# A hybrid attention layer: scores with queries on partitions and a kept row maximum, and a reordered projection and feed-forward

### What does this kernel compute?

```python
def layer(x):                                   # x: (8, 8192, 1024) float32
    h = rmsnorm(x, g_attn)
    qa, ka, va, qb, kb, vb = split(h @ w_in + b_in)   # 8+2+2 heads (A), 8+8+8 heads (B), 64 wide
    oa = banded_attention(rope(qa), rope(ka), va, n_back=127, sinks=sinks)
    # B: three branches (window, dilation) = (128,1), (512,4), (2048,16), bias by distance;
    # each gives o and lse = m + log(denom), merged per position by softmax(lse)
    ob = sum(softmax(stack(lses))[..., None] * stack(outs))
    mixed = concat([rmsnorm(oa, g_out_a), rmsnorm(ob, g_out_b)])
    x = x + mixed @ w_o
    h = rmsnorm(x, g_ffn)
    x = x + (silu(h @ w_gate) * (h @ w_up)) @ w_down  # 1024 -> 2816 -> 1024
    return rmsnorm(x, g_final)

def banded_attention(q, k, v, n_back, bias=None, sinks=None):
    # per block of 128 queries: 128 keys before it and its own 128
    s = q * 64 ** -0.5 @ kw.T (+ bias); s = where(mask, s, -inf)
    m = max(s, axis=-1); m = maximum(m, sinks)        # with sinks
    p = exp(s - m); denom = sum(p) (+ exp(sinks - m))
    return p @ vw / denom, m + log(denom)
```

### What does the change do?

The projection and attention now share one block of buffers. The projection has 22 groups for each T (rotary halves laid out so that no head is projected twice), three PSUM banks, and the next tile's normalisation and transposes placed between the groups; all casting of the weights of later stages is on GpSimd, one job at every fourth group. In attention a job is four units of one head (512 jobs for 1024 before): queries lie on partitions, against all 128 rows of a zero-padded query tile; VectorE adds the mask and takes the negated row minimum of the negated scores in one instruction for each unit, ScalarE takes the exponential with that as bias, TensorE transposes the probabilities, VectorE copies them, and they are the stationary operand against the values. Branches of group B are stored apart with their maxima and joined 512 rows at a time, the minima on VectorE and the rest on GpSimd, while attention goes on. Attention's work on all engines starts after the projection (INTERLEAVED is False). The FFN weights Wo, Wg and Wu are loaded at the start of attention. The feed-forward stage reads finished head outputs; the final norm's pieces of one pair go between the groups of the next, and the front's pieces start at the fifth group.

```diff
-    def phase_a():
+    def mixer():
...
+        def pe_group(T, l):
+            g = NG * T + l
+            h = hT[T % 2]
+            if l == 0:
+                pe.wait_ge(s_hT, 4 * T + 4)
+            if g >= NMM:
+                pe.wait_ge(*mm_free(g - NMM))
+            for k in range(8):
+                if l < 14:
+                    ins = pe.matmul(mm[g % NMM][:, :], lhsT=Wp[:, k, l * 128:(l + 1) * 128], rhs=h[:, k, :],
+                                    start=(k == 0), stop=(k == 7))
+                else:
+                    tt, part = divmod(l - 14, 2)
+                    c0, n = ((1920, 512), (1792, 128))[part]
+                    ins = pe.matmul(mm[g % NMM][:, 0:n], lhsT=h[:, k, tt * 128:(tt + 1) * 128],
+                                    rhs=Wp[:, k, c0:c0 + n], start=(k == 0), stop=(k == 7))
+            ins.then_inc(s_mm, 1)
...
+        def pool_wjob(ji):
+            src, ncol, dst, gt, k = wjobs[ji]
+            i = ji % 2
+            pool.wait_ge(d_wst[i], 16 * (ji // 2 + 1))
+            if ji >= 2:
+                pool.wait_ge(d_wbo[i], 16 * (ji // 2))
+            if gt is not None:
+                pool.tensor_scalar(out=wbo[i][:, 0:ncol], in0=wst[i][:, 0:ncol], scalar1=gt[:, k:k + 1], scalar2=None,
+                                   op0=ALU.mult).then_inc(s_wc, 1)
+            else:
+                pool.tensor_copy(out=wbo[i][:, 0:ncol], in_=wst[i][:, 0:ncol]).then_inc(s_wc, 1)
+
...
+        def pe_scores(J):
+            p, kind, s, c, br, q, h = jobs[J]
+            dl, i = DILS[br], p % 2
+            if J == first_of[p]:
+                pe.wait_ge(d_q[i], nq[p])
+                pe.wait_ge(d_k[i], nk[p])
+            for pair in range(2):
+                if J >= 1:
+                    pe.wait_ge(s_max, 4 * (J - 1) + 2 * pair + 2)
+                for t in (2 * pair, 2 * pair + 1):
+                    off = unit_off(br, q, t)
+                    lhsT = at["qz"][i][h][:, off:off + dl * 127 + 1:dl]
+                    if has_prev(s, br, q, t):
+                        k0 = 2048 + off - 128 * dl
+                        ins = pe.matmul(sps[pair][:, t % 2, :], lhsT=lhsT,
+                                        rhs=at["kb"][i][:, k0:k0 + dl * 255 + 1:dl], start=True, stop=True)
+                    else:
+                        k0 = 2048 + off
+                        ins = pe.matmul(sps[pair][:, t % 2, 128:256], lhsT=lhsT,
...
+        def pe_trans(J):
+            p, kind, s, c, br, q, h = jobs[J]
+            pe.wait_ge(s_exp, J + 1)
+            if J:
+                pe.wait_ge(s_cp, J)
+            for t in range(4):
+                for part in ((0, 1) if has_prev(s, br, q, t) else (1,)):
+                    ins = pe.transpose(out=tpb[:, t, part, :], in_=at["P"][J % 3][:, t, part * 128:(part + 1) * 128],
+                                       identity=idb_t[:])
+            ins.then_inc(s_tr, 1)
+
+        def pe_pv(J):
+            p, kind, s, c, br, q, h = jobs[J]
+            vg = J // 8
+            if J % 8 == 0:
+                pe.wait_ge(d_v[vg % 2], nv[vg])
+            pe.wait_ge(s_cp, J + 1)
+            if J and evA[J - 1]:
+                pe.wait_ge(s_eva, evA[J - 1])
+            if J and evB[J - 1]:
+                pe.wait_ge(s_evb, evB[J - 1])
+            for t in range(4):
+                parts = (0, 1) if has_prev(s, br, q, t) else (1,)
+                vi = v_index(br, q, t)
+                for part in parts:
+                    ins = pe.matmul(pv[:, t, :], lhsT=at["PT"][J % 2][:, t, part, :],
+                                    rhs=at["vt"][vg % 2][:, vi[part], 65 * h:65 * h + 65], start=(part == parts[0]),
+                                    stop=(part == 1))
+            ins.then_inc(s_pv, 1)
+
+        def pe_step(i):
+            if i < NJ:
+                pe_scores(i)
+            if 0 <= i - LT < NJ:
+                pe_trans(i - LT)
+            if 0 <= i - LP < NJ:
...
+        def dve_max(J):
+            p, kind, s, c, br, q, h = jobs[J]
+            vg = J // 8
+            if kind == "B" and J % 8 == 0:
+                dve.wait_ge(d_mk[vg % 2], nmk[vg])
+            if J >= 2:
+                dve.wait_ge(s_exp, J - 1)
+            if kind == "B" and h == 0 and pair_no[J // 2] >= 3:
+                n = pair_no[J // 2]
+                dve.wait_ge(d_us[n % 3], 16 * (n // 3))
+            mask = mkA[:, :] if kind == "A" else at["mk"][vg % 2][:, h, :]
+            for t in range(4):
+                if t % 2 == 0:
+                    dve.wait_ge(s_sc, 2 * J + t // 2 + 1)
+                lo = 0 if has_prev(s, br, q, t) else 128
+                dve.tensor_tensor_reduce(out=at["ssb"][J % 2][:, t, lo:256], in0=sps[t // 2][:, t % 2, lo:256],
+                                         in1=mask[:, lo:256], scale=-0.125 if kind == "A" else -1.0,
+                                         scalar=nsink_t[:, 2 * c + h:2 * c + h + 1] if kind == "A" else 3.0e38,
+                                         op0=ALU.add, op1=ALU.min, accum_out=neg_max(J, t)).then_inc(s_max, 1)
+
+        def dve_copy_pt(J):
+            dve.wait_ge(s_tr, J + 1)
+            if J >= 2:
+                dve.wait_ge(s_pv, J - 1)
+            dve.tensor_copy(out=at["PT"][J % 2][:].rearrange("p t k q -> p (t k q)"),
+                            in_=tpb[:].rearrange("p t k q -> p (t k q)")).then_inc(s_cp, 1)
+
...
+        def act_step(i):
+            if i < NJ:
+                p, kind, s, c, br, q, h = jobs[i]
+                if i >= 3:
+                    act.wait_ge(s_tr, i - 2)
+                for t in range(4):
+                    act.wait_ge(s_max, 4 * i + t + 1)
+                    lo = 0 if has_prev(s, br, q, t) else 128
+                    ins = act.activation(out=at["P"][i % 3][:, t, lo:256], in_=at["ssb"][i % 2][:, t, lo:256],
+                                         func=AF.Exp, scale=-1.0, bias=neg_max(i, t))
+                ins.then_inc(s_exp, 1)
+                if kind == "A":
+                    if evA[i] > 4:
+                        act.wait_ge(s_eva, evA[i] - 4)
+                    act.activation(out=at["wa"][i % 4][:], in_=at["nmA"][i % 4][:], func=AF.Exp, scale=1.0,
+                                   bias=sink_t[:, 2 * c + h:2 * c + h + 1]).then_inc(s_wa, 1)
+            J = i - LP
+            if 0 <= J < NJ and jobs[J][1] == "B":
+                act.wait_ge(s_pv, J + 1)
+                act.activation(out=at["usb"][pair_no[J // 2] % 3][:, :, jobs[J][6], 0:65], in_=pv, func=AF.Copy
+                               ).then_inc(s_evb, 1)
...
+        FRONT = {0: ("x", 0), 4: ("t", 0), 5: ("x", 1), 9: ("t", 1), 10: ("x", 2), 14: ("t", 2), 15: ("x", 3),
+                 19: ("t", 3)}
+        events = [("x", 0), ("x", 1), ("t", 0), ("x", 2), ("t", 1), ("x", 3), ("t", 2), ("t", 3), ("prep", 0)]
+        wj = 0
+        step = 0
+        for T in range(NT):
+            for l in range(NG):
+                events.append(("g", NG * T + l))
+                if l in FRONT and T + 1 < NT:
+                    events.append((FRONT[l][0], 4 * (T + 1) + FRONT[l][1]))
+                if T >= 1 and l % 4 == 2 and wj < NJW:
+                    events.append(("w", wj))
+                    wj += 1
+                if INTERLEAVED and T >= 4:
...
+        n_proj = len(events)
+        while step < NSTEP:
+            events.append(("a", step))
+            step += 1
...
+            sp.wait_ge(s_, v_)
+        sp.dma_start(out=weights[2][:], in_=wbf_o.rearrange("(k p) c -> p k c", p=128)).then_inc(d_w[0], 16)
+        for j, (W, src) in enumerate(((weights[0], wbf_g), (weights[1], wbf_u))):
+            for k0 in range(0, 8, 2):
+                rows = slice(k0 * 128, (k0 + 2) * 128)
+                sp.dma_start(out=W[:, k0:k0 + 2, :],
+                             in_=src[rows, :].rearrange("(k p) c -> p k c", p=128)).then_inc(d_w[1 + j], 16)
+        run(events[n_proj:])
...
-                            mi = 0 if pz["grp"] == "A" else br * 4 + hi
-                            dve.wait_ge(s_s, J + 1)
-                            if J >= NSS:
-                                dve.wait_ge(s_p, J - NSS + 1)
-                            dve.tensor_tensor(out=ssb[J % NSS][:].rearrange("p (u c) -> p u c", u=2),
-                                              in0=sps[J % 2][:, :].rearrange("p (u c) -> p u c", u=2),
-                                              in1=masks[:, mi:mi + 1, :].broadcast_to([128, 2, 256]),
-                                              op=ALU.add).then_inc(s_add, 1)
-                        j = idx - LA
...
-            BEHIND = {0: [(0, 0)], 1: [(1, 0)], 3: [(0, 1)], 4: [(1, 1)], 5: [(2, 0)], 7: [(3, 0)], 8: [(4, 0)],
-                      9: [(2, 1)], 11: [(3, 1)], 12: [(4, 1)], 13: [(5, 0)], 17: [(5, 1)]}
-
-            def stages(f, R):
-
-                return [(s, 2 * R + tt) for s, tt in BEHIND.get(f, [])] if R < NR else []
-
+            AHEAD = {4: [("sq", 0)], 5: [("root", 0)], 6: [("mx", 0)], 7: [("sq", 1)],
```

(129 more changed lines are left out.)

1453 lines of the change are left out of this document (772 added, 681 removed).

### Where does the old version spend its time?

How to read it: one execution, slowest core, us unless ns; L and a number is a source line. 1 busy time by engine, 2 the same in 40 slices (tenths; PEclk the granted TensorE clock), 3 DMA queues, 4 the chain that set the end, 5 groups by cost and what they waited for, 6 DMA issues and landing times.

```text
span 5180.6 us, 88512 instructions; the slowest of 8 cores (5144.4 to 5180.6 us)
## 1 busy us (share of the span) xinstructions
PE 4414.5 (85%) x31696; PEld 2987.5 (58%) x31696; DVE 1920.6 (37%) x3289; ACT 1602.1 (31%) x2938; POOL 388.9 (8%) x631
## 2 busy tenths in 40 slices
PE   3777777877879999899985999999999999999999
PEld 1333333455556676566663666666666666666666
DVE  2333333355655555455542322322232233223222
ACT  2222222144434444444432222222222222222222
POOL 0011101100010000000000000000000000000000
PEclk9888888955555555555557999999999999999999
DMA  5455443333242112222005110111011011101110
GB/s 180 144 178 178 146 127 120 96 80 89 67 128 59 32 28 59 71 59 59 18 13 192 50 50 30 46 50 49 27 50 50 31 45 50 50 30 46 50 44 23
DMA packets 211643, 374.17 MB, mean 72 GB/s; under 512 B 30096, under 2 KB 147472, under 8 KB 208144
## 3 DMA queue, kind: packets, MB, share of 16 engines
q1 hardware_dynamic: 211216, 368.49, 23.1%
HBM read 243.49 MB, written 124.94 MB: 71 GB/s over the span
## 4 chain that ended last, share of the span: by engine, by line
PE 71%; DVE 7%; DMA 7%; issue 6%; ACT 5%; SPq 2%; POOL 1%; ACTq 0%; DVEq 0%; POOLq 0%
PE pg L938 16%; PE acc L641 14%; PE pm L952 12%; PE mm L269 11%; PE sps L614 6%; PE pm L920 5%; PE sps L617 4%; DMA uin<-usc 3%; PE tpu L657 2%; DVE ssb L736 1%; DVE uin L1081 1%; PE tp L260 1%; ACT junk L297 1%; ACT accsb L711 1%; DVE hb L342 1%
## 5 line engine op out<-in xcount | busy, mean ns | idle before, releaser
L736 DVE TENSOR_TENSOR ssb<-sps,masks 128x512 f32<-128x512 f32 x1024 | 706.1, 691 | 635.5 <-ACT pT L702 334.1
L702 ACT ACTIVATE pT<-ssb 128x512 bf16<-128x512 f32 x1024 | 644.5, 630 | 931.4 <-DVE ssb L736 724.4
L641 PE MATMUL acc<-pT,vt 128*65 128x32 bf16 (+1 forms) x6608 | 841.2, 300 | 93.4 <-ACT accsb L711 82.0
L938 PE MATMUL pg<-h2T,Wg 128*128 128x256 bf16 x5632 | 763.7, 281 | 148.1 <-DVE actT L1108 126.6
L938 PE MATMUL pg<-h2T,Wu 128*128 128x256 bf16 x5632 | 754.4, 278 | 0.0
L641 PEld LDWEIGHTS acc<-pT,vt 128*65 128x65 bf16 x6608 | 574.3, 167 | 290.8 <-issue 290.5
L938 PEld LDWEIGHTS pg<-h2T,Wg 128*128 128x128 bf16 x5632 | 558.2, 100 | 249.3 <-issue 156.0
L952 PE MATMUL pm<-Wd,actT 128*128 128x512 bf16 x2816 | 613.0, 379 | 0.0
L938 PEld LDWEIGHTS pg<-h2T,Wu 128*128 128x128 bf16 x5632 | 563.7, 100 | 77.2
L269 PE MATMUL mm<-hT,Wp 128*128 128x512 bf16 x2304 | 530.2, 395 | 0.0
L1012 ACT ACTIVATE sg<-pg 128x256 f32<-128x256 f32 x704 | 261.7, 382 | 803.8 <-PE pg L938 778.9
(11 more groups left out here) (67 smaller groups left out, 3140.3 us busy)
## 6 DMA issues: line engine op xcount, KB each, us to landing
usc<-usb SPq DMA_DIRECT2D x16, 2080.0 KB, 11.8
uin<-usc SPq DMA_DIRECT2D x64, 520.0 KB, 5.4
xt<-x SPq DMA_DIRECT2D x64, 512.0 KB, 3.6
x<-x SPq DMA_DIRECT2D x64, 512.0 KB, 6.2
y<-x SPq DMA_DIRECT2D x64, 512.0 KB, 2.9
qkt<-ob SPq DMA_DIRECT2D x208, 128.0 KB, 2.4
vt<-vsc SPq DMA_DIRECT2D x16, 1040.0 KB, 11.4
qt<-qkt SPq DMA_DIRECT2D x32, 512.0 KB, 11.9
```

Of the source, the lines that this page charges most:

```text
L641: ins = pe.matmul(acc[bank][0:65, c0:c0 + dl * (n - 1) + 1:dl], lhsT=vt[br][slot][:, vu, vh * 65:(vh + 1) * 65], rhs=pT[J % NPT][:, p0:p0 ...
L702: act.activation(out=pT[J % NPT][:], in_=ssb[J % NSS][:], func=AF.Exp, scale=pz["scale"]).then_inc(s_p, 1)
L736: dve.tensor_tensor(out=ssb[J % NSS][:].rearrange("p (u c) -> p u c", u=2), in0=sps[J % 2][:, :].rearrange("p (u c) -> p u c", u=2), in1=m ...
L938: ins = pe.matmul(pg[n % NPG][:, w, :], lhsT=W[:, k, f * 128:(f + 1) * 128], rhs=h2T[R % 2][:, k, :], start=(k == 0), stop=(k == 7))
```

### How long did it take before?

| | |
|---|---|
| time, two runs | 5183.02 and 5295.26 us, median 5239.14 us |
| profiled execution | 5181.6 us, span of the slowest core 5180.6 us |
| busy: TensorE, its weight load, VectorE | 4414.5, 2987.5, 1920.6 us |
| busy: ScalarE, GpSimd | 1602.1, 388.9 us |
| granted TensorE clock, mean over the core | 0.786 |
| moved by DMA | 374.17 MB |

### What happened to the run time?

Faster: a run takes 5.3% less time than it did.

Against the kernel before, the changed kernel takes 0.9466 of the time, 95% interval 0.9449 to 0.9482. Its shortest execution took 4899.36 us.

The account below looks back on a forecast made before the run. Prediction: TensorE waits for operands in projection and feed-forward and is 88% busy in attention at clock 0.50; 5181 - 170 + 295 - 200 = 5106 us, given as 5100, range 4920 to 5330.

Parts of the forecast that it names:

- Feed-forward, forecast at 200 us less: Feed-forward: most of 126.6 us of actT waits and some other idle time go, weights' wait moves to attention; 200 us less.
- the finer order of the pieces: Feed-forward: pieces spread finer save some of the stage's 120 us of other idle time.
- 50 had been forecast for that: Start of attention: the weights' transfer ahead of the first queries adds about 50 us.
- Attention, forecast at 1950 us: Attention: 3.5 us a job plus the weights' transfer ahead of the first queries make 1950 us, 295 more.
- handoffs through single banks: Attention: single banks between TensorE and VectorE bring a job to 3.5 us, with TensorE's instructions at about 2.9 us.
- 130 us for finishing: Attention on VectorE: finishing the sliding-window heads and minima takes about 0.13 ms.
- VectorE's work was put at 1.61 ms: Attention: reductions and copies of 512 jobs take 1.48 ms, finishing the sliding-window heads and minima about 0.13 ms.
- The copy of 1024 columns: Attention on VectorE: each job's copy of 1024 columns takes about 1.2 us, by the slope between two measured add durations.
- The minimum output: Attention on VectorE: the minimum output adds some time to each of 2048 reductions.
- The strongest way to a slower kernel: Attention: minimum output costs ScalarE's accumulator read, 190 ns, giving VectorE 390 us more, time about 5330 us; slower had chance 0.26.
- Projection, forecast at 170 us less: Projection: interleaved transposes hide most of a 308.1 us wait for normalised rows, four of 26 groups go; saving 170 us.
- the counterweight that the prediction named: Projection: against the saving stand three PSUM banks instead of six and GpSimd weight casts, waiting for DMA, before rotary sums.

### Why the prediction's sum came out too cautious

The prediction had 5106 us as its sum and 5100 us as its time, 1.6% less than the profiled 5181. The measured ratio is 0.9466 (0.9449 to 0.9482), 4902.1 us on a core of the undisturbed die. The direction was right; the fall of about 278 us is more than three times the forecast one, and as an absolute time 4902.1 us lies 18 us below the low end of the range, 4920.

**The main cause.** The changed kernel is faster because its feed-forward stage lost 320 us (2474 to 2154) and its projection 135 us (last matmul at 901.0 us for 1036.3), while attention with the hand-over to it gained 177 us. The largest single part of the 320 us is not an operation but the moment of a DMA. The kernel before asked for the attention rows of a pair only after it had stored the pair before, and VectorE, which works in order, stood at their first use: 170.5 us in all in the stage. TensorE then waited 126.6 us for actT (the product of gate and up that the down projection reads), and the granted clock was 0.54 in the 5 us around the end of the stall that was looked at. With that one load issued earlier in the kernel before, and nothing else, the span was 5028.7 us for 5180.6 and the stage 152 us less. The ratio of executions, 0.9624 (0.9566 to 0.9681), says more, but against executions of the kernel before that were 0.5 to 0.9% longer than elsewhere. With the loads of attention rows and residual rows put back behind the stores in the changed kernel, its feed-forward work in the order of before, the stage took 158 us more; that order alone had changed nothing.

**Feed-forward, forecast at 200 us less, measured 320.** The term that was too small is this one. The prediction let most of the 126.6 us of waiting for actT go without giving a cause, and expected the finer order of the pieces to save some of the other idle time. The second step was wrong: with the coarse order of before the stage took 2154 us, the same as with the finer one. The load's place was never a term. The prediction also counted only waits. From the first to the last gate matmul the kernel before took 2373.8 us (2779.2 to 5153.0) and with the early load 2212.1 (2789.0 to 5001.1), 162 less, though TensorE waits 116 us less for actT (126.6 to 10.1) and 15 us more for mT, the transposed attention rows that the output projection reads. The rest goes with the clock, 0.95 in that stretch before and 0.99 with the early load. The Trainium skill says in TensorE: Matmul & The Clock Gate, section HAM oscillation — how this bites in real kernels, that a loop which waits for DMA in each pass can find its clock lowered again in each pass. The windows of 5 us around one stall of 4.68 us, at 1.00, 1.00, 0.54 and 0.78, agree for that pass.

The changed kernel's stretch is 2089.0 us (2785.4 to 4874.4), 123 less than with the early load alone, at a clock of 1.00; in that step the division left the stage and the wait for mT (73.2 us with the early load) went to nothing. No run took the division out alone, so this share is argued. The weights' earlier load gave 36 us: from the end of attention to the first gate matmul it is 73 us before (2706 to 2779) and 37 after (2748 to 2785). It cost 47 us on the other side: from the last projection matmul to attention's first instruction on VectorE it is 61.7 us for 14.6, since that instruction waited 59.1 us for its mask behind those weights. 50 had been forecast for that.

**Attention, forecast at 1950 us, measured 1833 with the same 47 us counted in.** The prediction reached 3.5 us a job from VectorE's work, TensorE's instructions at 1.2 GHz and handoffs through single banks. The trace has 3.5 us a job too, but for another reason, so that agreement is luck. The sum itself was loose as well: 3.5 us times 512 is 1792 us, and with its 50 us for the weights and 130 us for finishing it gives 1972, not 1950. These steps and prices failed:

- VectorE's work was put at 1.61 ms; it is busy for 1169 us. The copy of 1024 columns was put at 1.2 us from rows in fp32; it takes 0.688 us. The same engine takes 0.679 us for 512 columns of fp32 out of PSUM in the kernel before. The Trainium skill, VectorE: DVE Perf Modes, section Why PSUM operands drop a tier, lets an instruction with a PSUM operand run in the doubled mode at most, and one in fp32 in the single mode only. These two durations, nearly the same for twice the columns in bf16, agree with that.
- The minimum output adds an accumulator read of 83 ns, not 190, and it does not add up: consecutive minima start 0.345 us apart although each lasts 0.421. The strongest way to a slower kernel, 390 us for this output, did not come. Its price was not worked out either: 390 us on 5106 would be 5496 us, and the prediction has about 5330.
- TensorE's granted clock in the stage was 0.61 on average, not 0.50, its work 2.4 us a job (1242.55 us for 512) and not 2.9, and VectorE waited only 22.1 us for scores. So the handoffs are not what sets the pace.

What sets it beside VectorE's 2.3 us a job is DMA: 534 us, 1.0 us a job. VectorE waited 296.6 us for output stores. A pair of jobs takes 4 us, its store is issued four jobs after its first minimum and lands 3.8 us later, and with three buffers the buffer is needed again two jobs after the issue. And it waited 237.6 us for the rows of a join, because one buffer makes load and GpSimd's 13.6 us follow each other. With a fourth output buffer the kernel's span fell by 108 us, with a second join buffer whose load is issued earlier by 122, with both by 384. Attention from its first minimum then took 1412 us, against 1656 from the first bias add in the kernel before. The kernel with both took 0.8719 of the time of the kernel before (0.8702 to 0.8736). So the new attention is not slower for its arithmetic; it lost its gain to two waits that each hid the other.

**Projection, forecast at 170 us less, measured 135.** Fewer groups took 94 us of TensorE's busy time (728 to 634 up to the last projection matmul), at a clock of 0.89 for 0.87. The idle time fell only from 309 to 268 us: the wait for normalised rows went nearly away (308.1 to 18.5 us), and waits for unread PSUM banks came (74.6 us for the first rotary term, 84.8 us for the values), with VectorE waiting 129.0 us for GpSimd's rotary sums. GpSimd waited 340 us for the DMA of the weights that it casts in between (121.9, 95.6, 80.9 and 41.5). This is the counterweight that the prediction named, and it was sized 35 us too small. No run took it apart, so how much an earlier load of those weights would give is open.

**Errors of both signs.** Attention's forecast was 117 us too long and feed-forward's saving 120 us too small; projection's saving was 35 us too large. Together they are the 204 us between the sum of 5106 and the measured 4902, to within 2 us. What went unseen is common to the two large ones: the prediction costed instructions and banks, and never asked, for each load and store, when it is issued and when the next instruction of an in-order engine needs it. In attention this made the forecast too short, while VectorE's instructions and the handoffs, priced too high, made it too long, and the second was the larger.

### What carries over to other kernels?

When an engine's idle time is put down to a DMA, look in the timeline at the issue of that transfer before doing anything to the engine: a load issued behind the stores that wait for a pair's last result, and needed at once, cost about 160 us over the 32 pairs, and moving one statement won that back. In a pipeline of buffers add up the round, job time times buffers against the time from last write to landed store, and for a ring of load, reduce, join the sum of all of its links against the jobs between two turns. If two waits stand in the same engine's stream, removing one may only lengthen the other (237.6 to 401.7 us and 296.6 to 431.0 us here), so judge them by removing both.

### What was unexpected of the hardware?

- Minima with an accumulator output on VectorE overlap: 0.421 us each, 0.083 us for the accumulator read, and starts only 0.345 us apart.
- GpSimd's power of 24 columns takes 4.18 us, more than its multiplication of 1536 columns (2.76 us), and one of 8 columns 1.64 us; these two powers are 5.8 of the 13.6 us of a join.
- A stall of TensorE of 4.68 us (in the kernel before) cost more than itself: the 5 us in which it ended had a granted clock of 0.54 and the next 5 us one of 0.78, though TensorE was busy throughout the latter.
